# Mixture-of-experts stage on eight cores: expert blocks of 256 rows instead of 128, 15 overflow blocks at the end instead of 31 in between, rows moved through a token table

## The diff under test

A block now has room for 256 rows: w1 and w3 run with 256 columns for each 128x128 piece of weights, w2 twice with 128 rows. The 32 blocks of the experts come first; 15 gathered blocks for experts with more than 256 rows come after all of them (before, 31 blocks for those over 128 stood between the others). `xbuf` is gone: the normed rows are stored in token order, and a table in DRAM holds for each slot of each expert the token and the row of `obuf` to write, filled by indirect scatters of 8 bytes during the attention stage and read back once. GpSimd gathers a block's rows by the table (two gathers of 128 rows) and scatters its results by it (two scatters); slots that no token took are out of bounds and move nothing. `xbuf`'s zero fill is gone. The final gathers become plain loads by SyncE. The ring of weights keeps its four places; the row tiles and output tiles have room for two blocks. The index arithmetic moves in part from between the stages into the router's chunks (seven more dependent steps of VectorE each).

```diff
 NE = 32
-NOV = 31
+NOV = 15
 NBLK = NE + NOV
+CAP = 256
+FAR = 65536
...
-    xbuf = nc.dram_tensor("xbuf", [NBLK * 128, D], BF16, kind="Internal").ap()
-    obuf = nc.dram_tensor("obuf", [NBLK * 128, D], F32, kind="Internal").ap()
+    xn3d = nc.dram_tensor("xn3d", [NCH * 128, D], BF16, kind="Internal").ap()
+    obuf = nc.dram_tensor("obuf", [2 * NCH * 128, D], F32, kind="Internal").ap()
+    tab = nc.dram_tensor("tab", [128 * NE * 16, 2], I32, kind="Internal").ap()
+    tab_rows = tab.rearrange("(p n) r -> p (n r)", p=128)
+    tab_pairs = tab.rearrange("(n t) r -> n (t r)", t=2)
...
-            wring = sbn(pbc, "wring", 3, [128, 3, 4096], BF16)
...
+            wring = sbn(pbc, "wring", 4, [128, 3, 4096], BF16)
+            pc = ExitStack()
+            with pc:
+                xbT = sbn(pc, "xbT", 2, [128, 8, CAP], BF16)
+                hgT = sbn(pc, "hgT", 2, [128, 4, CAP], BF16)
+                slt = sbn(pc, "silu", 2, [128, 512])
+                ob = sbn(pc, "ob", 2, [128, 2, D])
+                stc = sbn(pc, "stc", 3, [128, 4])
...
             def wtile(n, m):
-
-                return wring[n % 4][:, m, :] if n % 4 < 3 else xn3B[:, 4 * m:4 * m + 4, :].rearrange("p a b -> p (a b)")
-
-            def xrow(n):
-                return xn3B[:, 12 + n % 4, :]
-
-            def rgt(k, c):
-                return wring[k][:, c % 4 // 2, :].bitcast(F32)[:, c % 2 * D:(c % 2 + 1) * D]
+                return wring[n % 4][:, m, :]
+
+            def xrow(n, t):
+                return xn3B[2 * (n % 2) + t][:]
+
+            fjunk = slt[1][:].bitcast(BF16)
+            gf = flat(xbT[0]).bitcast(F32)
+
+            def rgt(c):
+                return wring[c % 4][:].rearrange("p m f -> p (m f)").bitcast(F32)[:, 0:2 * D].rearrange("p (k d) -> p k d", k=2)
 
             def yot(c):
-                return wring[2][:, c % 3, :].bitcast(F32)[:, 0:D]
+                return wring[c % 3][:, 2, :].bitcast(F32)[:, 0:D]
 
 
             seq = ([((e + 0.5) / NE, e) for e in range(NE)]
-                   + [(0.14 + 0.85 * ((j % 16) + (0.5, 0.9)[j // 16]) / 16, NE + j) for j in range(NOV)])
+                   + [(1.0 + j, NE + j) for j in range(NOV)])
             seq = [blk for place, blk in sorted(seq)]
...
             def rows_T(n):
-                pe.wait_ge(xb_in[n % 4], 16 * (n // 4 + 1))
-                if n >= 2:
-                    pe.wait_ge(xbT_rdy, n - 1)
-                for k in range(8):
-                    ins = pe.transpose(out=xbT_bank[n % 2][:, k * 128:(k + 1) * 128], in_=xrow(n)[:, k * 128:(k + 1) * 128],
-                                       identity=identb[:])
-                ins.then_inc(xbT_ps, 1)
+                pe.wait_ge(xb_in[n % 2], 32 * (n // 2 + 1))
+                for t in range(2):
+                    if n:
+                        pe.wait_ge(xbT_rdy, 2 * (n - 1) + t + 1)
+                    for k in range(8):
+                        ins = pe.transpose(out=xbT_bank[t][:, k * 128:(k + 1) * 128],
+                                           in_=xrow(n, t)[:, k * 128:(k + 1) * 128], identity=identb[:])
+                    ins.then_inc(xbT_ps, 1)
 
             def up(n):
-                pe.wait_ge(xbT_rdy, n + 1)
+                pe.wait_ge(xbT_rdy, 2 * n + 2)
                 pe.wait_ge(gath_in[n % 4], 48 * (n // 4 + 1))
-                if n >= 2:
-                    pe.wait_ge(hg_rdy, n - 1)
-                for m in range(2):
-                    w = wtile(n, m).rearrange("p (k f) -> p k f", k=8)
-                    for fc in range(4):
-                        for kc in range(8):
-                            ins = pe.matmul(banks[2 * (n % 2) + m][:, fc * 128:(fc + 1) * 128],
-                                            lhsT=w[:, kc, fc * 128:(fc + 1) * 128], rhs=xbT[n % 2][:, kc, :],
-                                            start=kc == 0, stop=kc == 7)
-                    ins.then_inc(up_ps, 1)
+                for q in range(2):
+                    if n:
+                        pe.wait_ge(hg_rdy, 2 * (n - 1) + q + 1)
+                    for m in range(2):
+                        w = wtile(n, m).rearrange("p (k f) -> p k f", k=8)
+                        for i in range(2):
+                            fc = 2 * q + i
+                            for kc in range(8):
+                                ins = pe.matmul(banks[2 * q + m][:, i * CAP:(i + 1) * CAP],
+                                                lhsT=w[:, kc, fc * 128:(fc + 1) * 128], rhs=xbT[n % 2][:, kc, :],
+                                                start=kc == 0, stop=kc == 7)
+                        ins.then_inc(up_ps, 1)
 
             def down(n):
                 w = wtile(n, 2).rearrange("p (k f) -> p k f", k=4)
-                pe.wait_ge(hg_rdy, n + 1)
-                for half in range(2):
-                    if n:
-                        pe.wait_ge((ob_a, ob_v)[half], n)
-                    for fc in range(4):
-                        ins = pe.matmul(banks[4 + half][:], lhsT=hgT[n % 2][:, fc, :], rhs=w[:, fc, half * 512:(half + 1) * 512],
-                                        start=fc == 0, stop=fc == 3)
-                    ins.then_inc(dn_ps, 1)
+                pe.wait_ge(hg_rdy, 2 * n + 2)
+                for t in range(2):
+                    for half in range(2):
+                        if 2 * n + t:
+                            pe.wait_ge((ob_a, ob_v)[half], 2 * n + t)
+                        for fc in range(4):
+                            ins = pe.matmul(banks[4 + half][:], lhsT=hgT[n % 2][:, fc, t * 128:(t + 1) * 128],
+                                            rhs=w[:, fc, half * 512:(half + 1) * 512], start=fc == 0, stop=fc == 3)
+                        ins.then_inc(dn_ps, 1)
...
+            def scatter_slots(c):
+                pool.wait_ge(picked_v, 9 + c + 1)
+                for k in range(2):
+                    pool.indirect_dma_start(
+                        out=tab[:, :], out_offset=bass.IndirectOffsetOnAxis(ap=desti[:, c, k:k + 1], axis=0),
+                        in_=rec[:, c, k, :], in_offset=None).then_inc(scat, 16)
+
+            pool.wait_ge(picked_v, 9)
+            pool.wait_ge(tab_st, 16)
             for c in range(NCH):
                 pool.wait_ge(ynrm_v, 2 * (c + 1))
-                pool.tensor_copy(out=xn3B[:, c, :], in_=xn3f[:]).then_inc(xn3B_rdy, 1)
+                if c >= 4:
+                    pool.wait_ge(xn3_st[c % 4], 16 * (c // 4))
+                pool.tensor_copy(out=xn3B[c % 4][:], in_=xn3f[:]).then_inc(xn3B_rdy, 1)
+                if c:
+                    scatter_slots(c - 1)
+            scatter_slots(NCH - 1)
             barrier(pool, 1)
+
+            last_row = pool.to_reg(NE * 128 - 1)
+            last_token = pool.to_reg(NCH * 128 - 1)
+            last_out = pool.to_reg(2 * NCH * 128 - 1)
+            last_pair = pool.to_reg(128 * NE * 8 - 1)
 
             def load_weights(n):
                 if n >= 4:
-                    pool.wait_ge(dn_ps, 2 * (n - 3))
+                    pool.wait_ge(dn_ps, 4 * (n - 3))
                 for m in range(3):
-                    pool.dma_start(out=wtile(n, m), in_=we_d[m][seq[n] * 128:(seq[n] + 1) * 128, :]).then_inc(gath_in[n % 4], 16)
-
-            for n in range(3):
-                load_weights(n)
-            pool.wait_ge(dest_rdy, 1)
-            pool.wait_ge(xz_st, 16 * 7)
-            for c in range(NCH):
-                for k in range(2):
-                    pool.indirect_dma_start(
-                        out=xbuf[:, :], out_offset=bass.IndirectOffsetOnAxis(ap=desti[:, c, k:k + 1], axis=0),
-                        in_=xn3B[:, c, :], in_offset=None).then_inc(scat, 16)
-            barrier(pool, 2)
-
-            last_row = pool.to_reg(NE * 128 - 1)
-            load_weights(3)
-            for n in range(4, NBLK):
-                if seq[n] < NE:
-                    load_weights(n)
-                else:
-                    j = seq[n] - NE
-                    pool.wait_ge(dn_ps, 2 * (n - 3))
-                    for m in range(3):
+                    if seq[n] < NE:
+                        pool.dma_start(out=wtile(n, m),
+                                       in_=we_d[m][seq[n] * 128:(seq[n] + 1) * 128, :]).then_inc(gath_in[n % 4], 16)
+                    else:
+                        j = seq[n] - NE
                         pool.indirect_dma_start(
                             out=wtile(n, m), out_offset=None, in_=we_d[m][:, :],
                             in_offset=bass.IndirectOffsetOnAxis(ap=idxWi[:, j:j + 1], axis=0), bounds_check=last_row,
                             oob_is_err=False).then_inc(gath_in[n % 4], 16)
-            for i in range(3):
-                pool.wait_ge(ob_st[i], 16 * NBLK // 3)
-            for c in range(NCH):
-                if c >= 4:
-                    pool.wait_ge(fin_acc, 2 * (c - 3))
-                for k in range(2):
+
+            def load_slots(j):
+                if j < NOV:
+                    if j == 0:
```

(200 more changed lines are left out.)

138 lines of the change are left out of this document (44 added, 94 removed).

## The computation

```python
D_MODEL, N_EXPERTS, MOE_TOPK, EXPERT_FF = 1024, 32, 2, 512

def hierarchical_moe(xn, w_rg, b_rg, w_re, b_re, w1, w3, w2):
    ...
    expert = g_idx[:, None].astype(jnp.int32) * EXPERTS_PER_GROUP + top_i.astype(jnp.int32)
    ...
    def block_ffn(args):
        tok, e = args
        xb = xt[tok]
        hb = jax.nn.silu(xb @ w1[e]) * (xb @ w3[e])
        return hb @ w2[e]
    ...
    y = jnp.einsum('nk,nkd->nd', gate.astype(xt.dtype), y_assign)

x = x + hierarchical_moe(rmsnorm(x, norm_moe_g[l]), w_rg[l], b_rg[l], w_re[l], b_re[l], w1[l], w3[l], w2[l])
return rmsnorm(x, norm_f_g)
```

## Where the time went without the edit

| what | value |
|---|---|
| time, three runs | 3442.9 us (median), 3424.82, 3504.52 |
| profiled execution, span of the slowest core (core 6) | 3460.9 us; its own time on the device is not given beside it |
| spans of the eight cores | 3375.5 to 3460.9 us |
| busy, whole span | PE 1951.0 us (56%), DVE 1208.9 (35%), ACT 1157.5 (33%), POOL 666.8 (19%) |
| DMA, q0 (issued by GpSimd) | 219.21 MB, 38.2% of 16 engines |
| DMA, q1 (hardware queue) | 208.59 MB, 19.0% of 16 engines |
| HBM read | 660.27 MB |
| expert blocks, first matmul to last | about 2345 to 3385 us |

### Profiler output for the unedited kernel

How to read it: one execution, slowest core, us unless ns; L and a number is a source line. 1 busy time by engine, 2 the same in 40 slices (tenths; PEclk the granted TensorE clock), 3 DMA queues, 4 the chain that set the end, 5 groups by cost and what they waited for, 6 DMA issues and landing times.

```text
span 3460.9 us, 45535 instructions; the slowest of 8 cores (3375.5 to 3460.9 us)
## 1 busy us (share of the span) xinstructions
PE 1951.0 (56%) x13864; PEld 1209.6 (35%) x13864; DVE 1208.9 (35%) x2656; ACT 1157.5 (33%) x2073; POOL 666.8 (19%) x876
## 2 busy tenths in 40 slices
PE   1487778878677777862455555505344454444441
PEld 1143444433333333331243434304333343334430
DVE  1365566575627547370033333320000000000007
ACT  1366566654344443431243334301111111111113
POOL 3233333312241221311000000041111111111103
PEclk9798899899889899986777777657677777767665
DMA  8877865332342432417200000099999999999997
GB/s 195 181 155 181 182 157 126 122 131 107 95 143 74 104 128 80 128 62 136 55 13 19 13 19 7 1 192 185 182 184 188 189 190 187 188 191 190 200 184 303
DMA packets 140940, 464.27 MB, mean 134 GB/s; under 512 B 21024, under 2 KB 43808, under 8 KB 112160
## 3 DMA queue, kind: packets, MB, share of 16 engines
q0 software_dynamic: 67072, 219.21, 38.2%
q1 hardware_dynamic: 64416, 208.59, 19.0%
q10 hardware_dynamic: 9216, 33.56, 3.0%
HBM read 660.27 MB, written 101.97 MB: 220 GB/s over the span
## 4 chain that ended last, share of the span: by engine, by line
PE 30%; DMA 29%; DVE 15%; issue 11%; ACT 5%; another core or an unknown queue 4%; POOL 3%; DVEq 1%; POOLq 1%; SPq 1%; ACTq 0%
DMA s_xn3B<-xbuf 10%; DMA s_wring<-w2r 8%; PE bank L493 7%; DVE s_cacc L1429 5%; PE bank L473 5%; PE bank L824 5%; DMA s_xTs<-xT_seq 2%; PE bank L757 2%; DMA x1s<-s_x1o 2%; DMA s_Wkv<-w_xkv 2%; DMA s_xt<-xseq 2%; PE bank L707 2%; PE bank L836 2%; POOL s_xTb L1882 1%
## 5 line engine op out<-in xcount | busy, mean ns | idle before, releaser
L493 PE MATMUL bank<-s_wsb,s_xTb 128*128 128x512 bf16 x1536 | 366.5, 393 | 29.8 <-DMA s_wsb<-wst 14.5
L1812 DVE TENSOR_TENSOR s_hgT<-bank,s_silu 128x512 bf16<-128x512 f32 x63 | 43.6, 691 | 952.4 <-PE bank L824 845.7
L1429 DVE SCALAR_TENSOR_TENSOR s_cacc<-s_pre,s_convw,s_cacc 128x512 f32<-128x512 f32 x480 | 360.8, 752 | 38.8 <-ACT s_cacc L922 4.7
L811 PE MATMUL bank<-s_identb,s_xn3B 128*128 128x128 bf16 x504 | 56.7, 283 | 496.5 <-DMA s_xn3B<-xbuf 496.5
L824 PE MATMUL bank<-s_xbT,s_wring 128*128 128x128 bf16 x3072 | 253.1, 263 | 113.4 <-DMA s_wring<-w2r 95.1
L824 PEld LDWEIGHTS bank<-s_xbT,s_wring 128*128 128x128 bf16 x3072 | 247.4, 123 | 118.0 <-issue 118.0
L1244 ACT COPY s_xbT<-bank 128x1024 bf16<-128x1024 bf16 x63 | 63.7, 1012 | 566.2 <-PE bank L811 566.2
L1882 POOL TENSOR_SCALAR s_xTb<-s_xTs,s_gmix 128x512 bf16<-128x512 f32 x128 | 200.4, 1567 | 152.4 <-DMA s_xTs<-xT_seq 151.8
L811 PEld LDWEIGHTS bank<-s_identb,s_xn3B 128*128 128x128 bf16 x504 | 44.3, 127 | 522.1 <-issue 519.5
L493 PEld LDWEIGHTS bank<-s_wsb,s_xTb 128*128 128x128 bf16 x1536 | 148.2, 100 | 204.7 <-issue 54.7
L473 PE MATMUL bank<-s_xTb,s_Wk 128*128 128x512 bf16 x768 | 210.6, 424 | 0.0
(11 more groups left out here) (273 smaller groups left out, 3475.2 us busy)
## 6 DMA issues: line engine op xcount, KB each, us to landing
s_wsb<-wst SPq DMA_DIRECT2D x74, 1024.0 KB, 5.0
s_xt<-xseq ACTq DMA_DIRECT2D x64, 512.0 KB, 5.5
s_xTs<-xT_seq SPq DMA_DIRECT2D x128, 256.0 KB, 4.3
obuf<-s_ob SPq DMA_DIRECT2D x63, 512.0 KB, 13.4
s_wring<-w1r POOLq DMA_DIRECT2D x25, 1024.0 KB
s_wring<-w3r POOLq DMA_DIRECT2D x25, 1024.0 KB
s_wring<-w2r POOLq DMA_DIRECT2D x25, 1024.0 KB
wst<-w_in POOLq DMA_DIRECT2D x16, 1024.0 KB, 14.4
```

Of the source, the lines that this page charges most:

```text
L493: ins = pe.matmul(bk[:], lhsT=xin(s)[:, kc, c * 128:(c + 1) * 128], rhs=w[:, kc, off:off + 512], start=kc == 0, stop=kc == 7)
L811: ins = pe.transpose(out=xbT_bank[n % 2][:, k * 128:(k + 1) * 128], in_=xrow(n)[:, k * 128:(k + 1) * 128], identity=identb[:])
L1429: dve.scalar_tensor_tensor(out=cacc[n % 4][:], in0=pre[n % 4][:, j:j + 512], scalar=convw[:, ci, j:j + 1], in1=cacc[n % 4][:], op0=ALU.mul ...
```

## Expected

Weight load and TensorE alternating bounds the expert stage: 1150 us plus 475 plus 90 of first loads is 1715, before 1128; 3443 + 587 + 5 = 4035, less a little for faster transfers: 4020 us, range 3780 to 4200.

## Measured

New time over old: 1.134, so slower.

The changed kernel takes 3902.95 us (median of four runs, 3902.24 to 3942.1), the kernel before 3456.57 us. The ratio is 1.134, with a 95% interval of 1.124 to 1.145: slower by 446 us.

A forecast was written before the change was run, and what follows sets the result against it.

The forecast's parts named there:

- weight load and TensorE would alternate: Expert stage: TensorE waits until the load has drained, the next load until TensorE is done; 41 us for each of 28 blocks, 1150.
- TensorE's part of a turn: Expert stage, block with weights: w1 and w3 about 8.5 us, w2 3.5 to 3.8, transposes 2, together 14 us.
- The wait: Expert stage, block with weights: 20 us of weights, some 3 of rows and stores, 4 of issue and landing.
- The blocks at the end: Turns that load no weights: 13 us of TensorE, 9 of seven indirect issues, about 3 of landing; 25 us each, 475 in all.
- The count: Expert stage: 28 blocks with a weight load and the remaining 19 turns without.
- The attention stage: Stage before the experts: longer routing adds 15 us.
- the plain loads: End of the kernel: plain loads take off 10 us.
- faster transfers while other cores pause: Whole kernel: a little taken off the sum for this, from 4035 to 4020 us.
- strongest way to the other side: Expert stage: gathers land promptly between weights, direct blocks 20 us, empty ones 12, end near 3250 us; faster by over 2%: 0.12.

## Review

### Why the prediction was right

The prediction said 4020 us, slower by over 2% with a chance of 0.80, because weight load and TensorE would alternate. Measured were 3903 us, and the traces show that alternation.

**The main cause.** What GpSimd issues, the weight loads, row gathers and stores, goes through one queue (q0) in the order of issue, and the change put the row gathers into it behind a weight load that starts only when TensorE has finished a block. TensorE needs the rows to start on the next, so the load and TensorE alternate: 13.7 us of TensorE plus 22.7 us of waiting make a turn, the time from block to block, of 36.4 us (the mean of 29 such turns is 36.0), where the kernel before spent about 22 on a block with a load. With nothing but the order of GpSimd's issues changed, the gathers one block ahead, the kernel took 3376.9 us instead of 3903; with the gathers merely put in front of the weight load of the same turn it took 3469 us. The prediction read this from the diff's loop and from two readings of the trace of before: a load that landed 44.6 us after its issue with another ahead of it, and two last loads 20 us apart. The traces bear it out: TensorE started on a block's rows 16.1 us after the last gather's issue where a weight load stood ahead of it in the queue, and 4.5 us after it where the load stood behind. The Trainium skill, "DMA: Bandwidth & Descriptors", sections "SWDGE vs HWDGE vs iDMA" and "Two DMAs through the same engine are not ordered", states that GpSimd's path has a single queue allocated and that within one queue of one DMA engine the descriptors start in order; the 16.1 and the 4.5 us agree with both statements.

**TensorE's part of a turn** was put at 14 us; it took 13.7. **The wait** was put at 27 us (20 of weights, 3 of rows and stores, 4 of issue and landing); it was 22.7 in the turn shown and 22.1 in the mean of 29. This is the term that was mis-sized most: about 5 us in each of 28 or 29 turns. With one turn more than reckoned they took 1045 us where 1150 was forecast. The page after gives the time from issue to landing of each kind of weight load (KB, median us):

```profile
s_wring<-w1r POOLq DMA_DIRECT2D x32, 1024.0 KB, 8.6
s_wring<-w3r POOLq DMA_DIRECT2D x32, 1024.0 KB, 12.9
s_wring<-w2r POOLq DMA_DIRECT2D x32, 1024.0 KB, 17.9
```

The last of the three is issued 1.1 us after the first (2929.41 after 2928.28), so a whole load lands 19 us after its first issue (an estimate from the medians), near the 20 of the forecast. The issues of stores and gathers go under it: from about 2947.3, where that puts the landing, to TensorE's start at 2950.42 are 3.1 us, and 7 had been added for them in a row.

**The blocks at the end** were put at 25 us each; 15 whole turns took 24.5 in the mean on the slowest core (3427.03 to 3795.19). The timeline after shows such a turn: TensorE's transposes wait for gathers that move nothing, behind seven issues of GpSimd.

```profile
3600.82 1.87 PE L825 MATMUL bank<-s_identb,s_xn3B 128*128 128x128 bf16 x16 [11.00 <-DMA s_xn3B<-xn3d,s_ovslot]
...
3614.95 0.99 POOL L2030 DMA_INDIRECT s_wring<-w1r,s_idxWi  x1 [14.16 <-PE bank L853]
...
3622.81 1.02 POOL L2055 DMA_INDIRECT s_xn3B<-xn3d,s_ovslot  x1 [0.31 <-issue]
...
3625.15 1.86 PE L825 MATMUL bank<-s_identb,s_xn3B 128*128 128x128 bf16 x16 [10.97 <-DMA s_xn3B<-xn3d,s_ovslot]
```

The count was off: the prediction had 28 turns with a load and 19 without. On the slowest core one overflow block is in use (behind its gather TensorE waited 22.2 us, at a DMA share of 0.84), so there were 29 with a load, and of the other 18 the last three, which have hardly any rows left to wait for, took 25.1 us together. So the turns without a load took 393 us where 475 was forecast. With one overflow block instead of 15 the kernel took 3594 us, so the empty blocks cost 309 to 335 us, a cost of its own. They are not what made the kernel slower: with all 15 and the gathers one block ahead it took 3377 us. That order also made an empty turn shorter, 16.9 us for 24.5; had they stayed at 24.5, it would have ended near 3490 by estimate, about 1% above the kernel before. So the saved loads alone just about pay for them.

**The attention stage**, with the router's longer steps, was to become 15 us longer; it became three times that. From the first cast of a chunk's rows to the last are 509.0 us before (1733.70 to 2242.66) and 553.5 after; here are the first and the last row of after, on GpSimd:

```profile
1729.49 1.04 POOL L2010 CAST s_xn3B<-s_xn3f 128x1024 bf16<-128x1024 f32 x1 [60.66 <-DVE s_xn3f L1717]
...
2282.96 1.04 POOL L2010 CAST s_xn3B<-s_xn3f 128x1024 bf16<-128x1024 f32 x1 [27.30 <-DVE s_xn3f L1717]
```

That is 44.5 us over 15 chunks, 3.0 us each. In the last chunk VectorE's added steps run from 2296.23 to 2299.19, also 3.0 us. That fits if they stand on the chunk's path in full, but no run takes them out, and TensorE also ran slower there: the windows of these stretches, before (core 6) and after (core 4), have the same matmuls at a granted clock of 0.73 and 0.65, with 18 us more of busy time.

```profile
1733.00:2243.00 510.00, 261.82 (x2072) 204.57 (x2073) 176.34 (x522) 196.24 (x410) 15.94 (x16) 0.73 0.04 12
...
1729.00:2283.00 554.00, 280.16 (x2071) 217.01 (x2072) 207.35 (x717) 196.38 (x410) 42.85 (x44) 0.65 0.05 18
```

How much of the 44.5 us belongs to which stays open. It was paid back at the stage's border: from the last cast to the first block's first copy of transposed rows it was 105.7 us before and 48.9 after, since the rows need no scatter behind three weight loads any more. The first blocks then wait for their loads all the same.

**The whole sum.** From the last cast to the end of the last w2: 1141.6 us before, 1537.3 after, 395.7 more; the attention stage 44.5 more; the end 4.3 more (80.9 against 76.6, where I had 10 less: the plain loads saved nothing); the mixer 4.2 less. Together 440.3 us, the difference of the two spans. That the forecast came within 3% is in part luck: against the traces the expert stage was put some 190 us too long (about 100 in the turns with a load, 80 in those without), and some 60 us were missing elsewhere (30 in the attention stage, 14 at the end, 18 because it started from 3443 and the profiled execution of before took 3461), and the last 15 us were taken off for faster transfers while other cores pause. Mechanism and direction don't hang on that: 29 turns of 36.0 us where the kernel with the gathers ahead takes 22.0 are an estimated 406 of the 446 us lost.

The prediction's strongest way to the other side, gathers that land promptly with blocks at 20 and 12 us and an end at 3250 us, names what the kernel with the gathers one block ahead does. It ended at 3377 us; on its slowest core a turn with a load took 22.0 us and an empty one 16.9.

### What to carry to other kernels

Before a transfer is moved to another engine's queue, write down the order in which that queue will see it, and ask for each entry what must finish before the entry ahead of it can even start; here some quarter of a megabyte of rows (128 in the mean) stood behind a load that waited for its own consumer. When neither the DMA share nor TensorE's busy share of a stage is near one (here 0.52 and 0.38), look for such a ring before looking for a slow engine: one block more of lead for the small transfer turned a loss of 13% into a gain of 2.5%. Padding blocks that load nothing are not free: at the end in a row each costs a turn of TensorE and of GpSimd's issues, 24 us in the changed kernel and 12 to 17 with the gathers ahead.

### What the hardware did that was not expected

With the gathers ahead, the blocks without rows wait for no transfer, and yet their turn differs by core. Windows of all cores in that kernel, 3120 to 3200 us; the rows are those of core 1, 2 and 5, in this order:

```profile
3120.00:3200.00 80.00, 79.91 (x667) 59.32 (x665) 18.67 (x27) 29.73 (x42) 55.28 (x56) 1.00 0.04 2
...
3120.00:3200.00 80.00, 79.56 (x562) 56.51 (x567) 15.69 (x23) 25.16 (x35) 47.07 (x47) 0.81 0.04 2
...
3120.00:3200.00 80.00, 66.22 (x440) 41.60 (x440) 12.86 (x19) 21.05 (x30) 34.80 (x35) 0.83 0.03 1
```

At 96 matmuls a turn these are 11.5, 13.7 and 17.5 us. Core 1 had the full clock of 2.4 GHz; core 2 was as busy at 0.81. On core 5 TensorE was not even busy all the time: in its timeline matmuls of w2 stand in ones, twos and fours, with idle times of about 1 us marked "issue" between them.

```profile
3205.87 1.14 PE L853 MATMUL bank<-s_wring,s_hgT 128*128 128x512 bf16 x4 [1.08 <-issue]
...
3208.08 0.59 PE L853 MATMUL bank<-s_wring,s_hgT 128*128 128x512 bf16 x2 [1.08 <-issue]
```

It goes by die: in the mean of 15 such turns at the end of the stage the four cores of die 0 took 11.7 to 13.7 us a turn and the four of die 1 15.6 to 16.9. In the three runs of this kernel of 3361.7, 3362.4 and 3376.9 us, which had one mean clock on both dies (0.81), every core of die 1 ended 34 to 122 us after every core of die 0; with the gathers ahead and one overflow block the dies ended together (3105.0 to 3128.3 and 3105.6 to 3134.1 us). Both fit empty blocks that cost more on die 1 and so set this kernel's time. What holds the matmuls apart these runs don't show, and it wasn't tried.

A weight load also seems to take less when the cores leave gaps: 19 us from first issue to landing in the changed kernel, at a DMA share of 0.52 over the stage, against 22 us a turn at a share of 1.01 with the gathers ahead. But TensorE's wait in the changed kernel, which holds the same turn's stores and gathers too, was 22.1 us in the mean. That speaks for those as the 3 us, and not for eight cores that hold each other up; no run separates the two.
